# A two-layer decoder trunk: output projection in another order with the router norm interleaved, row numbers as bf16 digits, expert weights converted during dispatch

## What was changed

- **Order of `wo`.** Chunks 0 and 1 run as before. Chunks 2 and 3 run by `WO_TAIL`: two tiles of chunk 2, then a tile of chunk 3 and one of chunk 2 in turn. Behind `(3, t)` VectorE makes the norm of tile t-1 by an `rsqrt` chain of its own, and TensorE transposes tile t-2 and computes the logits of tile t-3. The logits move to banks 6 and 7, and ScalarE's squares write a scrap tile of their own in bf16.
- **Row numbers.** `rows`, `avi`, `aoh` and `boh` become bf16. The product yields two small numbers per slot instead of two row numbers, and VectorE puts them together in four operations where there was one.
- **Weights.** The first expert tile's `whi` and `wlo` are made ahead of the end of the router, and those of the second and third inside dispatch, where before they came at the start of the expert loop.

```diff
@@ -122,12 +122,14 @@
+WO_TAIL = [(2, 0), (2, 1)] + [x for t in range(TT) for x in ((3, t), (2, t + 2))[:2 if t + 2 < TT else 1]]
+_wo = lambda l: [(("wo", l, c, t), True) for c in range(2) for t in range(TT)] + [(("wo", l, c, t), True) for c, t in WO_TAIL]
 TILES = [(("mem", l, c, t), False) for l in range(2) for c in range(2) for t in range(MT)]
 TILES += [(("qm", 0, 0, t), False) for t in range(TT)]
-TILES += [(("wo", 0, c, t), True) for c in range(4) for t in range(TT)]
+TILES += _wo(0)
 TILES += [(("kv", 0, c, t), False) for c in (0, 2, 1, 3) for t in range(TT)]
 TILES += [(("qm", 1, 0, t), False) for t in range(TT)] + [(("qs", 1, c, t), False) for c in range(2) for t in range(TT)]
-TILES += [(("wo", 1, c, t), True) for c in range(4) for t in range(TT)]
+TILES += _wo(1)
 TILE = {k: n for n, (k, _) in enumerate(TILES)}
@@ -193,7 +195,7 @@
         desc = sb("desc", [P, NEXP])
-        rows = sb("rows", [P, 2, NPAIR])
+        rows = sb("rows", [P, 2, NPAIR], BF16)
         iota_i = junk[:].bitcast(I32)
@@ -232,10 +234,11 @@
                    [("sgm", [P, 2, 2, P], F32), ("actm", [P, 2, 2, P], F32), ("rt", [P, 1408], F32),
-                    ("rT", [P, 2, KT, P], F32), ("avi", [P, NPAIR, 2, NTILE], F32), ("aoh", [P, NPAIR, NTILE], F32)],
+                    ("rT", [P, 2, KT, P], F32), ("avi", [P, NPAIR, 2, NTILE], BF16), ("aoh", [P, NPAIR, NTILE], BF16),
+                    ("square", [P, D], BF16)],
                    [("pad_e", [P, 6080], F32), ("wraw2", [P, 2048], F32)])
         X, gr = C["X"], E["gr"]
-        E["boh"] = E["rT"][:].rearrange("p a k n -> p (a k) n")
+        E["boh"] = E["rT"][:, 0].rearrange("p k n -> p (k n)").bitcast(BF16).rearrange("p (q n) -> p q n", n=P)
         C["pb1"] = C["hb2"][:, 0:D].rearrange("p (o n) -> p o n", o=1)
@@ -499,9 +502,9 @@
             link(pool.tensor_copy(desc[:], iota_i[:, 0:NEXP]))
-            link(pool.iota(iota_i[:, 0:NPAIR], pattern=[[0, TOPK], [P, TT]], base=-NOROW, channel_multiplier=1))
+            link(pool.iota(iota_i[:, 0:NPAIR], pattern=[[0, TOPK], [1, TT]], base=-NOROW // (TOPK * P), channel_multiplier=0))
             link(pool.tensor_copy(rows[:, 0, :], iota_i[:, 0:NPAIR]))
-            link(pool.iota(iota_i[:, 0:NPAIR], pattern=[[1, TOPK], [TOPK * P, TT]], base=-NOROW, channel_multiplier=TOPK))
+            link(pool.iota(iota_i[:, 0:NPAIR], pattern=[[1, TOPK], [0, TT]], base=0, channel_multiplier=TOPK))
             pool.tensor_copy(rows[:, 1, :], iota_i[:, 0:NPAIR]).then_inc(sem("consts"), 1)
@@ -655,10 +658,20 @@
                 act.wait_ge(sem("lg_ready"), l * TT + 4 * h + 4)
-                act.activation(logits_half(h), PS[0:20, 2 + h, :], ACT.Copy).then_inc(sem("lg_out"), 1)
+                act.activation(logits_half(h), PS[0:20, 6 + h, :], ACT.Copy).then_inc(sem("lg_out"), 1)
...
             def router_and_dispatch(l):
-                for t in range(TT):
+                for n in range(TT + 2):
+                    if n < TT:
+                        m = SQ_BASE[f"ffn{l}"] + n
+                        tile_out(act, ("wo", l, 3, n))
+                        act.wait_ge(sem("sq_ready"), m)
+                        act.activation(E["square"][:], X[:, n, :], ACT.Square, accum_out=ssqx[:, n:n + 1]).then_inc(sem("sq_ready"), 1)
+                    if n < 2:
+                        continue
+                    if n == TT:
+                        advance(CH["in", l, 0], 0)
+                    t = n - 2
                     act.wait_ge(h_ready, NT_BASE[f"ffn{l}"] + t + 1)
@@ -670,9 +683,9 @@
                 logits_out(l, 1)
+                advance(CH["in", l, 0], 2)
                 act.wait_ge(sem("dg_ready"), l + 1)
                 act.activation(rt(*DG), rt(*DG), ACT.Exp).then_inc(sem("eg_ready"), 1)
-                advance(CH["in", l, 0], 0)
                 act.wait_ge(sem("dm_ready"), l + 1)
@@ -806,7 +819,6 @@
             def ffn(l):
-                stats(f"ffn{l}", lambda t: X[:, t, :], TT, lambda t: tile_out(act, ("wo", l, 3, t)))
                 router_and_dispatch(l)
@@ -1059,6 +1071,7 @@
+                advance(CH["in", l, 0], 1)
                 dve.wait_ge(sem("cnwready"), l + 1)
@@ -1097,9 +1110,14 @@
                 dve.tensor_scalar(grp[:, 0:NOVER], slots[:, 0:NOVER], float(NEXP - 1), None, ALU.min).then_inc(sem("grp_ready"), 1)
+                advance(CH["in", l, 0], 2)
                 dve.wait_ge(sem("slots_ready"), l + 1)
-                dve.tensor_scalar(idx[:].rearrange("p w i -> p (w i)"), PS[:, 4, 0:2 * NTILE], float(NOROW), None, ALU.add
-                                  ).then_inc(sem("idx_ready"), 1)
+                pair = rt(288, 288 + NTILE)
+                link(dve.tensor_copy(pair, PS[:, 4, NTILE:2 * NTILE]))
+                link(dve.scalar_tensor_tensor(out=pair, in0=PS[:, 4, 0:NTILE], scalar=float(TOPK * P), in1=pair, op0=ALU.mult,
+                                              op1=ALU.add))
+                link(dve.tensor_scalar(idx[:, 1, :], pair, float(NOROW), None, ALU.add))
+                dve.tensor_single_scalar(idx[:, 0, :], idx[:, 1, :], 1, ALU.arith_shift_right).then_inc(sem("idx_ready"), 1)
@@ -1150,16 +1167,40 @@
-            def residual(l):
-                for c in range(4):
+            def residual_and_norm(l):
+                def add(c, t):
+                    key = ("wo", l, c, t)
+                    dve.wait_ge(pj_ready, TILE[key] + 1)
+                    if c == 0:
+                        dve.wait_ge(sem(f"x_in{t}"), 32 + 16 * l)
+                    xs = X[:, t, c * WC:(c + 1) * WC]
+                    dve.tensor_tensor(xs, xs, PS[:, 2 + TILE[key] % 4, 0:WC], ALU.add).then_inc(pj_v, 1)
+                def token_norm(t):
+                    name = f"ffn{l}"
+                    dve.wait_ge(sem("sq_ready"), SQ_BASE[name] + t + 1)
+                    rsqrt(rsx[:, t:t + 1], ssqx[:, t:t + 1], 1, D)
+                    if t == 0:
+                        dve.wait_ge(sem("gain_in"), 16 * GB[name])
+                        dve.wait_ge(xp_ready, JOB[HB_BEFORE[name]] + 1)
+                    if t >= 2:
+                        dve.wait_ge(xp_ready, JOB[name, t - 2, 1] + 1)
+                        dve.wait_ge(sem(f"hn_stored{t % 2}"), 16 * (l * (TT // 2) + t // 2))
+                    dve.scalar_tensor_tensor(out=hb[:, (t % 2) * D:(t % 2) * D + D], in0=X[:, t, :], scalar=rsx[:, t:t + 1],
+                                             in1=gb[:], op0=ALU.mult, op1=ALU.mult).then_inc(h_ready, 1)
+                for c in range(2):
                     advance(CH["wo", l, c])
                     for t in range(TT):
-                        key = ("wo", l, c, t)
-                        dve.wait_ge(pj_ready, TILE[key] + 1)
-                        if c == 0:
-                            dve.wait_ge(sem(f"x_in{t}"), 32 + 16 * l)
-                        xs = X[:, t, c * WC:(c + 1) * WC]
-                        dve.tensor_tensor(xs, xs, PS[:, 2 + TILE[key] % 4, 0:WC], ALU.add).then_inc(pj_v, 1)
+                        add(c, t)
+                advance(CH["wo", l, 2])
+                for c, t in WO_TAIL:
+                    add(c, t)
+                    if c == 3 and t >= 1:
+                        token_norm(t - 1)
+                token_norm(TT - 1)
+                advance(CH["in", l, 0], 0)
@@ -1260,10 +1301,9 @@
                                       ALU.subtract).then_inc(sem("ln_lo"), 1)
-            residual(0)
+            residual_and_norm(0)
...
             def ffn(l):
-                norm(f"ffn{l}", lambda t: X[:, t, :], TT, lo=False)
                 dispatch(l)
@@ -1317,7 +1357,7 @@
             head_lo(SH - 1)
-            residual(1)
+            residual_and_norm(1)
             ffn(1)
@@ -1332,29 +1372,32 @@
-            def norm_jobs(name, tiles, after=None):
+            def norm_jobs(name, tiles):
                 for t in range(tiles):
                     pe.wait_ge(h_ready, NT_BASE[name] + t + 1)
-                    for h in range(2):
-                        b = job((name, t, h))
-                        for k in range(4):
-                            at_ = (t % 2) * D + 4 * h + k
-                            ins = pe.transpose(PS[:, b, k * P:(k + 1) * P], hb[:, at_:at_ + KT * (P - 1) + 1:KT], ident[:])
-                        ins.then_inc(xp_ready, 1)
-                    if after:
-                        after(t)
+                    norm_job(name, t)
+            def norm_job(name, t):
+                for h in range(2):
+                    b = job((name, t, h))
+                    for k in range(4):
+                        at_ = (t % 2) * D + 4 * h + k
+                        ins = pe.transpose(PS[:, b, k * P:(k + 1) * P], hb[:, at_:at_ + KT * (P - 1) + 1:KT], ident[:])
+                    ins.then_inc(xp_ready, 1)
...
-                n = CH[kind, l, c]
-                chunk(n)
+                chunk(CH[kind, l, c])
                 for t in range(tiles):
...
                         halfway()
```

(34 more changed lines are left out.)

## The computation

```python
        x = x + jnp.concatenate([mixed.astype(x.dtype), mem_out.astype(x.dtype)], axis=-1) @ w_out
        x = x + hier_moe(rms_norm(x, ffn_norm_g[l]), router_g_w[l], router_g_b[l],
                         router_e_w[l], router_e_b[l], moe_w_in[l], moe_w_down[l])
...
def hier_moe(h, rg_w, rg_b, re_w, re_b, w_in, w_down):
    group_logits = tf @ rg_w.astype(jnp.float32) + rg_b.astype(jnp.float32)
    g_idx = jnp.argmax(group_logits, axis=-1)
    exp_logits = jnp.einsum("td,gde->tge", tf, re_w.astype(jnp.float32)) + re_b.astype(jnp.float32)
    top_v, top_i = lax.top_k(sel_logits, EXPERT_TOP_K)
...
        hu = jnp.einsum("td,edf->tef", t, w_in[g])
        a, u = jnp.split(hu, 2, axis=-1)
        act = jax.nn.silu(a) * u * gate[:, g, :, None].astype(hu.dtype)
        y = y + jnp.einsum("teh,ehd->td", act, w_down[g]).astype(jnp.float32)
```

## Baseline

| | before |
|---|---|
| median of 3 runs | 1543.94 us (1543.12 to 1546.3) |
| the profiled execution's own time | 1539.61 us |
| span of the profile | 1537.9 us |
| TensorE busy | 1277.1 us (83%) |
| VectorE busy | 886.3 us (58%) |
| ScalarE busy | 621.9 us (40%) |
| mean granted TensorE clock | 0.909 |

### Profiler output for the unedited kernel

How to read it: one execution, slowest core, us unless ns; L and a number is a source line. 1 busy time by engine, 2 the same in 40 slices (tenths; PEclk the granted TensorE clock), 3 DMA queues, 4 the chain that set the end, 5 groups by cost and what they waited for, 6 DMA issues and landing times.

```text
span 1537.9 us, 20329 instructions
## 1 busy us (share of the span) xinstructions
PE 1277.1 (83%) x7753; PEld 1034.5 (67%) x7753; DVE 886.3 (58%) x1534; ACT 621.9 (40%) x1163; POOL 204.6 (13%) x148
## 2 busy tenths in 40 slices
PE   3798995998698749999249999879998986799990
PEld 3676774655598648888139999755555975688770
DVE  3659979987522457777572135333443234577775
ACT  4431121134602326666332323446764031466650
POOL 1000000000000015665000000000000000365530
PEclk9799998999899869999759999989999997799995
DMA  7311200000230339999651010000003231699978
GB/s 276 83 31 27 56 28 28 1 1 14 111 109 34 133 125 373 380 378 341 248 196 40 29 49 22 1 1 1 1 1 116 91 120 45 229 377 374 369 252 328
DMA packets 90617, 208.23 MB, mean 135 GB/s; under 512 B 24693, under 2 KB 56439, under 8 KB 80536
## 3 DMA queue, kind: packets, MB, share of 16 engines
q1 hardware_dynamic: 57312, 158.35, 28.3%
q0 software_dynamic: 17856, 33.59, 5.9%
q10 hardware_dynamic: 15352, 14.98, 2.8%
HBM read 189.04 MB, written 49.28 MB: 155 GB/s over the span
## 4 chain that ended last, share of the span: by engine, by line
PE 71%; DVE 9%; DMA 8%; ACT 6%; issue 5%; SPq 0%; ACTq 0%; POOL 0%; DVEq 0%; POOLq 0%
PE PS L1365 8%; PE PS L1366 8%; PE PS L1367 8%; PE PS L1517 6%; PE PS L1505 3%; PE PS L1506 3%; PE PS L1507 3%; PE PS L1576 3%; PE PS L1486 3%; DMA yg<-ybuf 3%; PE PS L1342 3%; PE PS L1598 2%; PE PS L1600 2%; PE PS L1599 2%; DMA ybuf<-ysb,idx 2%
## 5 line engine op out<-in xcount | busy, mean ns | idle before, releaser
L1365 PE MATMUL PS<-whi,hth_a 128*128 128x256 f32 x768 | 218.9, 285 | 18.2 <-DVE htl_a L1261 12.6
L509 POOL DMA_INDIRECT xg<-hn,idx x62 | 64.2, 1036 | 1232.8 <-DVE idx L1101 1108.2
L1366 PE MATMUL PS<-wlo,hth_a 128*128 128x256 f32 x768 | 217.4, 283 | 0.0
L1367 PE MATMUL PS<-whi,htl_a 128*128 128x256 f32 x768 | 216.8, 282 | 0.0
L560 ACT ACTIVATE whi<-wraw 128x2048 fp32r<-128x2048 f32 (+1 forms) x81 | 153.2, 1896 | 131.2 <-PE PS L1367 73.0
L910 DVE TENSOR_TENSOR wlo<-wraw,whi 128x2048 fp32r<-128x2048 f32 (+1 forms) x81 | 182.7, 2259 | 16.4 <-ACT whi L560 16.3
L1365 PEld LDWEIGHTS PS<-whi,hth_a 128*128 128x128 f32 x768 | 147.5, 192 | 20.4 <-DVE htl_a L1261 13.5
L1366 PEld LDWEIGHTS PS<-wlo,hth_a 128*128 128x128 f32 x768 | 147.6, 192 | 0.2 <-issue 0.2
L1367 PEld LDWEIGHTS PS<-whi,htl_a 128*128 128x128 f32 x768 | 147.3, 192 | 0.0
L1505 PE MATMUL PS<-whi,xth 128*128 128x256 f32 x496 | 145.6, 293 | 0.0
L516 POOL DMA_INDIRECT ybuf<-ysb,idx x62 | 134.4, 2167 | 63.6 <-DVE ysb L1123 46.3
(11 more groups left out here) (245 smaller groups left out, 2615.9 us busy)
## 6 DMA issues: line engine op xcount, KB each, us to landing
wraw<-in_moe_w_in SPq DMA_DIRECT2D x62, 1024.0 KB, 8.8
dn<-in_moe_w_down SPq DMA_DIRECT2D x32, 512.0 KB, 9.5
yg<-ybuf SPq DMA_DIRECT2D x16, 1024.0 KB, 11.7
hb<-in_moe_w_down SPq DMA_DIRECT2D x30, 512.0 KB, 10.4
X<-in_x SPq DMA_DIRECT2D x16, 512.0 KB, 10.3
hn<-hb ACTq DMA_DIRECT2D x16, 512.0 KB, 2.7
wraw<-in_w_in_a SPq DMA_DIRECT2D x12, 512.0 KB, 5.3
wraw<-in_w_mem_kv SPq DMA_DIRECT2D x4, 1024.0 KB, 8.7
```

The lines of the kernel that those rows point to most:

```text
L1365: pe.matmul(o, hi(k)[:, tok], whi(n)[:, ws], start=k == 0, stop=False)
L1366: pe.matmul(o, hi(k)[:, tok], wlo(n)[:, ws], start=False, stop=False)
L1367: ins = pe.matmul(o, lo(k)[:, tok], whi(n)[:, ws], start=False, stop=k == nk - 1)
```

## On the chip

Run time went up by 0.69%.

| | before | after |
|---|---|---|
| median | 1543.94 us (7 runs, 1543.12 to 1547.55) | 1554.96 us (7 runs, 1551.35 to 1557.99) |
| ratio to before | | 1.0069, 95% interval 1.0055 to 1.0082 |
| span of the profile | 1537.9 us | 1552.6 us |

What follows compares the result with a forecast made beforehand. It took TensorE's work to be strung behind latency between the last output projection and the expert loop. 3.0 + 3.7 + 1.5 - 0.5 = 7.7 us a layer, 15.4 us in two, brings 1543.9 to 1528.5 us, range 1521 to 1538.

Steps and rivals of the forecast that it cites:

- Outside that it leaves TensorE's work as it is: Outside the stretch from last output projection to full-speed expert loop, TensorE's work was claimed unchanged; no cost was put in.
- A head start in the expert loop should last: Expert loop: it keeps TensorE busy throughout, so time gained before it, 7.7 us a layer, should stay gained.
- The rival: Dispatch: fourth to sixth tiles' weights load before the gather, 9.60 to 20 us a layer, 1549 us; slower at 0.04.
- Norm and router, forecast 3.0 us a layer: Behind the last projection product: interleaving cuts 6.9 us lost to some 3.9 us of waiting, gain 3.0 us.
- Row numbers, forecast 3.7 us a layer: One-hot product before dispatch: bf16 makes about 4.1 us of 7.4, and `avi` 0.4 us less, gain 3.7 us.
- First expert tile, forecast 1.0 us net: Ahead of the expert loop: conversions leave the chain, gain 1.5 us; gather meets earlier weight loads, loss 0.5 us.

## Review

### Why the prediction was wrong

**The main cause.** Two things outside the forecast's sum cost more than the sum. The larger is the burst of weight loads that the early conversions release just ahead of the expert loop, which slowed the loop by 7.0 and 7.8 us in the two layers. The other is a shift of addresses: the smaller bf16 row-number tile moved every later tile by 64 bytes. With an unused tile of 64 bytes put in its place, the changed kernel went from 1.0069 to 0.9985 of the time before, 13 us. With this pad, and with two of the early weight loads also made to wait until they start about when they did before, it went on to 0.9871, another 1.14% or 17.6 us. With neither, the change is 1.3% faster (1524.41 us against 1543.54 us); with both, it measured 0.7% slower.

**"Outside that it leaves TensorE's work as it is."** This step failed first. The instructions are the same, their pace is not: in the same 20 us of the output projection, at a granted clock of 1.00, TensorE did 174 products before and 169 after (0.117 and 0.120 us each from start to start). With the 64 bytes put back it did 174 again; the kernel before, shifted by 64 bytes the other way, did 171 and took 0.36% longer. The Trainium skill's page "SBUF — State Buffer", section "Operand start alignment", says that an operand must start at a multiple of its element size. All the addresses here meet that, and the runs show that such addresses can differ in speed.

**"A head start in the expert loop should last."** This step failed as well, and it is the one that turned a gain into a loss. The argument was that the loop keeps TensorE busy throughout. It did, but with DMA at a share of 1.01 and 388 GB/s beside it, and with three output buffers, so that the scatter of a tile has to land before the third next tile's output may be written. In the changed kernel the loop took 175.4 and 176.1 us instead of 168.4 and 168.3, and the scatter's landing (a median of 13.9 us in the loop's middle 60 us of layer 0) made 68.5% of the chain there, where before it had none. In two other kernels whose loops took 167 to 169 us, the same median was 10.9 and 11.1 us. The head start was 4 MB of weights, all issued within 3 us, and was followed by 23.5 us without a load. With the conversions left early and only two of these loads made to wait, the loops took 170.9 and 167.6 us. With the first three conversions themselves put back in their old places they took 168.2 and 167.2 us, and the kernel 1529.48 us, 11 us less than the padded kernel with them early. Over all traces: where the conversions were early and the loads went out at once, all six loops took 172.7 to 176.1 us; where the conversions were late, all six took 167.2 to 168.7; with the conversions early and the two loads made to wait, three took 167.6 to 170.9 and one 176.4. So the burst is shown to slow the loop, but it is not the only thing that decides.

**The rival.** The prediction named the burst, but priced it through the gather of the first tiles, 9.60 us becoming 20. The gather took 10.01 us. The burst's cost came later, in the loop.

**Norm and router, forecast 3.0 us a layer.** It was mis-sized: the stage from the projection's first product to the end of the logits became 0.3 us shorter in each layer. From the projection's last sum to the logits' end it took 15.9 us in layer 0, where the forecast's terms make 8.8 + 3.9 = 12.7. The missing term is the store of the sixth normed tile: it took 7.8 us beside the loads of down weights, and the last norm stood 2.3 us for it, behind which the transposes ran at 1.97 us instead of 1.09. With these loads held until the last norm, this tail took 12.3 us, and the whole kernel 8.3 us less. The slower products took about another 2.5 us of this stage (768 of them, 0.0033 us each). Part of the loss was made good by luck: the five tiles of router work ahead of the last product, forecast at 2.94 us each or 14.7 us, added only 12.8 us there (in the padded kernel, where products have their old pace).

**Row numbers, forecast 3.7 us a layer.** Near: 27.5 us from the end of the logits to `idx` became 24.2, a gain of 3.3. The product fell from 7.1 us to 1.0 us a layer, and VectorE's conversion of 2.19 us took its place in the chain, as forecast.

**First expert tile, forecast 1.0 us net.** Near: 1.0 and 0.3 us, since TensorE waited for the gather of tile 1 either way. Two things were missed. The conversions that bring this gain are the same that stand ahead of `idx`: with them back in their old places the way to `idx` was 2.1 us shorter and the way from there to tile 0's activations about 0.5 us longer, so they lost 1.6 us a layer before the loop began. And the gather's wait could shrink: with the two loads made to wait, tile 1 was ready for its transposes 9.2 us behind `idx` instead of 12.8. That gain is part of the 17.6 us above: in the traces the way from `idx` to tile 0's activations became 3.2 and 4.9 us shorter in the two layers, and the loops 4.5 and 7.6 us.

**What stays open.** Why 64 bytes change the products' pace was not resolved. Three starting addresses of `hth_a` (bytes 97888, 97824, 97952) gave 174, 169 and 171 products. The weight tiles that these products stream stood at the same bytes each time, so what matters is an address that moved, and of what the products read only the activation tiles did; how it acts is not shown. The two profiled executions with and without the pad differ by 6.6 us, not by 13, and where the rest lies no trace shows. Nor is it shown why the loop stays slow for some twenty tiles after a burst that is over before its third tile. The same kernel can have a fast and a slow loop: with the pad, the two loads made to wait and the down weights' loads held, layer 0 took 170.2 us and layer 1 176.4. And a scatter in the chain does not always make the loop longer: the kernel before had it in 38.7% of its chain in layer 1 between 1370 and 1440 us, and its loop took 168.3 us. A fourth output buffer, which would test the scatter directly, was not tried.

### What to carry to other kernels

Where a loop runs with TensorE and DMA both full, ask which transfer must land before a buffer turns round and how many us it has; work made ready earlier releases loads earlier, and a burst into such a loop can cost more than it brings, so release buffers and issue loads by separate rules. A wait that a store must meet (here two `hb` slots) has to be priced with the loads that run beside it. When a tile changes its size, keep the addresses of all tiles behind it by a pad, and compare the pace of an untouched stage first: it tells a layout effect from an effect of the change. Where runs of one kernel spread by 14 us, as the padded one's did, check which of them the profile shows before a stage of it is compared.

### What the hardware showed that was not expected

- A shift of the activation tiles, and of all tiles behind them, by 64 bytes changed the pace of 256-column fp32r products at a granted clock of 1.00 from 0.117 to 0.120 us (64 bytes down) or 0.118 us (64 bytes up), with the streamed weight tiles at unchanged addresses. In whole kernels of 1540 us the shifts were worth 13 us and 5.6 us.
- A 0.5 MB store on ScalarE's queue took 7.8 us beside 2 MB of loads issued by SyncE; with these loads held the median was 2.6 us.
- A loop at 388 GB/s held TensorE without a gap, with scatters landing in about 11 us where a trace gives the figure (two kernels at 386 and 387 GB/s); the same loop with scatters that landed in 13 to 14 us ran at 361 to 364 GB/s and 4 to 5% longer.
